# An expert layer's choice chain with second operands in PSUM and lists in groups of eight, and a 16-column fp32 product ahead of both layers' up-projections

## The chip, the cores and the metric

The kernel runs on one core of one Trainium2 chip. The metric is the time of one execution in device microseconds (us), as the median of several runs. A profile is taken of a further execution, whose records give the rows below. Engines are named as in the profile: PE is the matrix engine and PEld its weight loads, DVE the vector engine, ACT the scalar engine, POOL the GpSimd engine, SP the engine that issues most DMAs.

## The reference, cut to what matters

The program is a model of two parts on 256 tokens of width 1024; both parts have mixers and dense layers ahead of what this change touches. The second part ends each of its two layers with an expert layer. For every token, 8 heads score 2 x 128 keys, keep the 16 best of each half, add the two lists pairwise to 256 candidates, keep the best 16 of those, and turn them into a softmax gate. The 8 x 16 = 128 chosen experts of the token are then weighed by their gates.

```python
def peer_ffn(x, w_q, sub_keys, exp_u, exp_v):
    B, T, D = x.shape
    q = (x @ w_q).reshape(B, T, PEER_HEADS, 2, PEER_DKEY // 2)
    s = jnp.einsum('bthcd,hcnd->bthcn', q, sub_keys).astype(F32)
    top_s, top_i = lax.top_k(s, PEER_TOPK)
    cand_s = (top_s[..., 0, :, None] + top_s[..., 1, None, :]).reshape(B, T, PEER_HEADS, -1)
    cand_i = (top_i[..., 0, :, None] * PEER_NKEYS + top_i[..., 1, None, :]).reshape(B, T, PEER_HEADS, -1)
    best_s, pos = lax.top_k(cand_s, PEER_TOPK)
    idx = jnp.take_along_axis(cand_i, pos, axis=-1)
    gate = jax.nn.softmax(best_s, axis=-1)
    ...
    def block(args):
        xb, ib, gb = args
        h = jax.nn.gelu(jnp.einsum('md,mkd->mk', xb, exp_u[ib]).astype(F32), approximate=False)
        coef = (gb * h).astype(xb.dtype)
        return jnp.einsum('mk,mkd->md', coef, exp_v[ib])
```

There are 16,384 experts (`PEER_N_EXPERTS`), 8 heads (`PEER_HEADS`), `PEER_TOPK` is 16, and `PEER_NKEYS` is 128.

## The kernel before

**Order of the work.** Each engine's program is written out by hand, and semaphores order the engines among each other. On DVE the class `Order` issues an instruction and waits for its end (`do(...)`), only issues it (`do.also(...)`), or waits for all issued so far (`do.settle()`).

**Weights.** All weights stream through in tiles of 128 x 2048 fp32. SP loads a tile into a ring (`raw`), ACT rounds it to the fp32r format (`w_hi`, L2176), and DVE (L2453) or POOL (L1634) makes the rest (`w_lo`). A product of such operands is three fp32r products on PE: low-order by high, high by low, high by high. Products of plain fp32 operands are also in the program; each of them takes two passes on PE, which are two records in the trace.

**An expert layer.** Every expert is computed for every token, and the gates, which are zero for experts not chosen, are applied afterwards. The layer's steps on PE are these:

- The scores: 16 plain fp32 products of 256 columns (L1982). ACT copies them to SBUF (L2319).
- In layer 0 alone `lead_in(7)`, one fp32 transposition of the identity matrix (L1697) into bank 7, whose result nobody reads.
- `hidden(p)` for p = 0 to 23: the up-projections of pairs of expert tiles, 48 fp32r products of 256 columns each (L2017), 1152 products in all.
- Six transpositions of `sel` (L2062), which holds the chosen indices and the gates. PE waits for `sel_ready` ahead of them.
- `hidden(24)` to `hidden(47)`; from pair 25 to pair 46 64 groups of gate products (L1998, four plain fp32 products of 128 columns each) stand between the fp32r products.
- Down-projections (`output`, L2044, L2045, L2049, 512 columns), then `lead_in(7)` again, then `hidden(48)` to `hidden(63)` (768 products), then the remaining down-projections.

While PE runs pairs 0 to 23, DVE does `choose(t)` for the two halves of the tokens. It makes 16 lists of the best 16 (`top16`: maximum of eight, their indices, replace, maximum of eight, their indices, L2745 to L2757) out of `ss`, which lies within `hid`, casts their indices (L2765), adds the lists pairwise (L2769), makes 8 lists of the best 16 out of the sums, and looks up the chosen indices with an indicator over 16 positions: compare with a row of counting numbers in PSUM bank 0 (L2786), multiply by the indices (L2788), sum (L2789). Then ACT takes the exponential (L2382; it does that behind the gelu of pair 21), and DVE sums (L2841), inverts (L2842) and multiplies (L2844), which gives `sel_ready`. In the same stretch POOL makes `w_lo` of tiles 2 to 24.

The multiplication of the lookup has both operands in SBUF, and the comparison ahead of it has one in PSUM:

```python
for c in range(2):
    do(V.tensor_tensor(hot.rearrange("p h k a -> p (h k) a"), bcast(posf[:, c, :].unsqueeze(2), [P, PH * PK, PK]),
                       bcast(psum[0][:, 0:PK].unsqueeze(1), [P, PH * PK, PK]), ALU.is_equal))
    do(V.tensor_tensor(hot, hot, bcast(tf[:, :, c, :].unsqueeze(2), [P, PH, PK, PK]), ALU.mult))
```

Of the kernel before, what the change touches and what calls it, by code (L numbers as in the profile page):

```python
# [6 lines left out]
F32 = mybir.dt.float32  # L7
F32R = mybir.dt.float32r
U32 = mybir.dt.uint32
ALU = mybir.AluOpType  # L10
# [3 lines left out]
P = 128  # L14
D = 1024
S = 256
TT = S // P
# [96 lines left out]
KEYS, PH, PK = 128, 8, 16  # L114
# [53 lines left out]
def expert_at(q):  # L168

    if q < HELD or EXPERT_PAIRS <= q < EXPERT_PAIRS + EARLY:  # L170
        n = q if q < HELD else q - EARLY
        return "hidden", n, n if n < PAIRS else n + PAIRS
    n = q - HELD if q < EXPERT_PAIRS else q - EXPERT_PAIRS
    return "output", n, n + PAIRS if n < PAIRS else n + 2 * PAIRS
# [1168 lines left out]
def second_block(nc, ctx, m, base, erows, ecols, lora_w, side_w, keys, ln_rows, consts_b, spill, out):  # L1343

    raw, w_hi, w_lo, x, act_hi, act_lo, ident, psum = m.raw, m.w_hi, m.w_lo, m.x, m.act_hi, m.act_lo, m.ident, m.psum
    raw_loaded, hi_ready, lo_ready, tile_used = m.raw_loaded, m.hi_ready, m.lo_ready, m.tile_used
    V, A = nc.vector, nc.scalar
    total = base + TILES_B

    def sb(name, shape, dt=F32, stack=ctx):  # L1350
        return stack.enter_context(nc.sbuf_tensor(name, shape, dt))

    def sem(name):
        return ctx.enter_context(nc.semaphore(name))
# [118 lines left out]
    ss = tuple(pairs_of(32 + 4 * t, 4).rearrange("p j s -> p (j s)").rearrange("p (c n) -> p c n", n=KEYS) for t in range(TT))  # L1473
    pq, keys_sb = pairs_of(40, 4), pairs_of(44, 4)
    hot = pq.rearrange("p h s -> p (h s)").rearrange("p (h k a) -> p h k a", h=PH, k=PK)

    late = pairs_of(0, EARLY).rearrange("p j s -> p (j s)").rearrange("p (s j t) -> p s j t", s=SETS, j=LATE_J)
    ijg = sb("ijg", [P, 3, S], F32, peer)
    gating = ExitStack()
# [4 lines left out]
    choosing = ExitStack()  # L1484
    tops = sb("tops", [P, 2 * PH, PK], F32, choosing)
    topi = sb("topi", [P, 2 * PH, PK], U32, choosing)
    topf = sb("topf", [P, 2 * PH, PK], F32, choosing)
    best = sb("best", [P, TT, PH, PK], F32, choosing)
    pos = sb("pos", [P, PH, PK], U32, choosing)
    posab = sb("posab", [P, 2, PH * PK], U32, choosing)  # L1490
    posf = sb("posf", [P, 2, PH * PK], F32, choosing)
    sel = sb("sel", [P, TT, 3, PH * PK], F32, choosing)
    gsum = sb("gsum", [P, TT * PH], F32, choosing)
    choosing.close()
    summing = ExitStack()
    c_hi = sb("c_hi", [P, 2, 2 * S], F32R, summing)
# [35 lines left out]
    iota_ready = sem("iota_ready")  # L1532
# [17 lines left out]
    s_done, s_read = sem("s_done"), sem("s_read")  # L1550
# [129 lines left out]
    def _(pe):  # L1680
        mm = nc.tensor.matmul
# [13 lines left out]
        def lead_in(bank):  # L1695

            nc.tensor.transpose(psum[bank][:, 0:P], ident, ident)  # L1697
# [86 lines left out]
        for f in range(FT):  # L1784
            last = mm(psum[6 + f // 2][:, (f % 2) * S:(f % 2 + 1) * S], lora[W2[0], f * P:(f + 1) * P], side_t[W2[0], 0, :],
                      start=True, stop=True)
# [14 lines left out]
        for e in range(2):  # L1801
            for t in range(TT):
                for g in range(GP):
                    es = slice(e * GDK, (e + 1) * GDK)
                    last = mm(psum[4 + e][:, (t * GP + g) * P:(t * GP + g + 1) * P], kin[es, g, HALVES[t]], qin[es, g, HALVES[t]],
                              start=True, stop=True)
# [39 lines left out]
        for t in range(TT):  # L1846
            for g in range(GP):
                for c in range(CH):
                    if t or c:
                        mm(psum[6 + t][:, g * S:(g + 1) * S], qz[:, c, g, HALVES[t]], state[:, t * CH + c, g, :],  # L1850
                           start=g == 0 and c == (0 if t else 1), stop=False)
# [48 lines left out]
        for t in range(TT):  # L1900
            by_dve(f"d{LEVELS - 1}", t)
            for f in range(FT):
                for e in range(2):
                    hs, es = slice((2 * f + e) * RN, (2 * f + e + 1) * RN), slice(e * RN, (e + 1) * RN)
                    for c, cs in enumerate(chunks):
                        mm(psum[4 * t][cs, hs], lrk[cs, t, e, f, 0, :], nat["v"][cs, t, hs], start=True, stop=True)
                        last = mm(psum[4 * t + 2 + c][es, f * CHUNK_T:(f + 1) * CHUNK_T], nat["a"][cs, t, hs], dt_[cs, t, e, f, :],
                                  start=True, stop=True)
# [29 lines left out]
        for n in range(CHUNKS):  # L1938
            t, c = n // CH, n % CH
# [34 lines left out]
        def peer_layer(layer, split):  # L1974
# [5 lines left out]
            for t in range(TT):  # L1980
                for h in range(PH):
                    last = mm(psum[4 * (1 - t) + h // 2][:, (h % 2) * 2 * KEYS:(h % 2 + 1) * 2 * KEYS], pq[:, h, HALVES[t]], keys_sb[:, h, :],  # L1982
                              start=True, stop=True)
# [67 lines left out]
                        last.then_inc(half_done, 1)  # L2051
                last.then_inc(tile_used, 1)

            if layer == 0:
                lead_in(7)
            for p in range(HELD):
                hidden(p)
                if p == SELECTED:
# [11 lines left out]
            for o in range(EARLY, EXPERT_PAIRS):  # L2070
                output(o)

        peer_layer(0, 8)


# [16 lines left out]
        for t in range(TT):  # L2092
# [3 lines left out]
            n = (t + 1) * P  # L2096
# [64 lines left out]
        natural("oout", 0, (1,))  # L2161
        natural("oout", 1, half=half_done)
        peer_layer(1, 16)


# [277 lines left out]
    def _(dve):  # L2443
        do = Order(dve, dve_own)

        def bcast(ap, shape):
            return ap.broadcast_to(shape)
# [116 lines left out]
        r, k = rkv[:, 0, :, :], rkv[:, 1, :, :]  # L2564
# [143 lines left out]
        for n in range(CHUNKS):  # L2708
            t, c = n // CH, n % CH
# [27 lines left out]
        def peer_layer(layer, t0):  # L2737
# [4 lines left out]
            def top16(streams):  # L2742

                for vals, top, _ in streams:
                    do.also(V.max(top[:, 0:8], vals))  # L2745
                do.settle()
                for vals, top, idx in streams:
                    do.also(V.max_index(idx[:, 0:8], top[:, 0:8], vals))  # L2748
                do.settle()
                for vals, top, _ in streams:  # L2750
                    do.also(V.match_replace(out=vals, in_to_replace=top[:, 0:8], in_values=vals, imm_value=-3e38))  # L2751
                do.settle()
                for vals, top, _ in streams:
                    do.also(V.max(top[:, 8:16], vals))
                do.settle()
                for vals, top, idx in streams:
                    do.also(V.max_index(idx[:, 8:16], top[:, 8:16], vals))  # L2757
                do.settle()

            def choose(t):  # L2760

                dve.wait_ge(s_read, 2 * layer + t + 1)
                for n in range(0, 2 * PH, 2):
                    top16([(ss[t][:, c, :], tops[:, c, :], topi[:, c, :]) for c in (n, n + 1)])
                do(V.tensor_copy(topf[:, :, :], topi[:, :, :]))  # L2765
                cand = ss[t][:, :, :].rearrange("p (h c) n -> p h (c n)", h=PH)
                for h in range(0, PH, 2):
                    for i in (h, h + 1):
                        do.also(V.tensor_tensor(cand[:, i, :].rearrange("p (a b) -> p a b", a=PK), bcast(tops[:, 2 * i, :].unsqueeze(2), [P, PK, PK]),  # L2769
                                                bcast(tops[:, 2 * i + 1, :].unsqueeze(1), [P, PK, PK]), ALU.add))  # L2770
                    do.settle()
                    top16([(cand[:, i, :], best[:, t, i, :], pos[:, i, :]) for i in (h, h + 1)])

                do(V.tensor_copy(gsum[:, 0:PH], best[:, t, :, 0]))
                do(V.tensor_tensor(best[:, t, :, :], best[:, t, :, :], bcast(gsum[:, 0:PH].unsqueeze(2), [P, PH, PK]), ALU.subtract),
                   best_ready if t else None)

                pf = pos[:, :, :].rearrange("p h k -> p (h k)")
                do.also(V.tensor_scalar(posab[:, 0, :], pf, 4, None, ALU.logical_shift_right))
                do(V.tensor_scalar(posab[:, 1, :], pf, PK - 1, None, ALU.bitwise_and))  # L2780
                do(V.tensor_copy(posf[:, :, :], posab[:, :, :]))
                tf = topf[:, :, :].rearrange("p (h c) k -> p h c k", c=2)
                dve.wait_ge(s_read, 2 * layer + 2)
                dve.wait_ge(iota_ready, layer + 1)
                for c in range(2):
                    do(V.tensor_tensor(hot.rearrange("p h k a -> p (h k) a"), bcast(posf[:, c, :].unsqueeze(2), [P, PH * PK, PK]),  # L2786
                                       bcast(psum[0][:, 0:PK].unsqueeze(1), [P, PH * PK, PK]), ALU.is_equal))
                    do(V.tensor_tensor(hot, hot, bcast(tf[:, :, c, :].unsqueeze(2), [P, PH, PK, PK]), ALU.mult))  # L2788
                    do(V.reduce_sum(sel[:, t, c, :], hot.rearrange("p h k a -> p (h k) a"), AXX))  # L2789
# [48 lines left out]
            for t in range(TT):  # L2838
                choose(t)
# [10 lines left out]
            for q in range(FIRST_GATED - 1, 2 * EXPERT_PAIRS):  # L2850
                kind, n, _ = expert_at(q)
# [168 lines left out]
def program(nc, x_in, weights, rows, cols, bgate, p_t, w_pe, final_row, identity, consts_a, erows, ecols, lora_w, side_w, keys, ln_rows,  # L3020
            consts_b, out):
    ctx = ExitStack()
    with ctx:
        m = Common(nc, ctx, weights)
        spill = nc.dram_tensor("spill", (SETS, P, LATE_J * SET_T), F32, kind="Internal").ap()
        first_block(nc, ctx, m, x_in, rows, cols, bgate, p_t, w_pe, final_row, identity, consts_a)
        second_block(nc, ctx, m, LAYERS * TILES_A, erows, ecols, lora_w, side_w, keys, ln_rows, consts_b, spill, out)
# [161 lines left out]
```

## Time and profile before

| what | value |
| --- | --- |
| time, median of 3 runs | 3286.3 us (3285.39 to 3286.97) |
| profiled execution, its own time | 3277.86 us |
| its span, first to last instruction | 3276.1 us |
| mean granted clock of PE in it | 0.991 |
| busy share of the span: PE, PEld, DVE, ACT, POOL | 97%, 86%, 66%, 46%, 15% |
| share of the chain that ended last: PE, DVE, ACT, issue | 44%, 13%, 2%, 1% |

The profiled execution is 8.4 us shorter than the median of the runs. A busy share is an average over the whole span: the records of consecutive products on PE overlap, and idle time shows where they leave a gap. The chain that ended last is followed back from the last instruction; the profile gives the shares of those engines alone, so they do not add up to 100%.

### The profile page before, as it was taken

The numbers are of one execution on the slowest core, as the hardware profiler recorded it, in microseconds if no ns is written. First come the engines' busy times: TensorE is split into PE (matmuls) and PEld (weight loads), VectorE is DVE, ScalarE is ACT, GpSimd is POOL, SyncE is SP. The second block draws the span as 40 slices with busy tenths as digits, with TensorE's granted clock in tenths as the row PEclk, the third lists the DMA queues.
The fourth block names the chain that finished last, engine by engine and source line by source line (L and its number), as shares of the span: only waits on it lengthen the run. The fifth ranks groups of instructions, "written<-read, shape, count | busy, mean of one in ns | idle before, by whom it ended". The sixth has DMA issues, their size and how long they took to land.

```text
span 3276.1 us, 49484 instructions
## 1 busy us (share of the span) xinstructions
PE 3177.3 (97%) x20649; PEld 2808.9 (86%) x20649; DVE 2158.1 (66%) x3111; ACT 1499.7 (46%) x1717; POOL 504.6 (15%) x278
## 2 busy tenths in 40 slices
PE   8999999999999999989999999999999999999998
PEld 7797889797978897877999989888769999989887
DVE  5775665577766655685987755555677977655555
ACT  6444454464444544612444444444344444444443
POOL 0000000000000000010776600000003766300000
PEclk9999999999999999999999999999999999999999
DMA  5454645444545454303444475555424444565553
GB/s 214 164 191 164 217 174 189 166 155 167 199 165 211 178 194 172 129 28 116 171 165 154 152 254 200 193 192 193 167 90 155 170 165 155 203 223 193 193 193 126
DMA packets 87657, 565.12 MB, mean 173 GB/s; under 512 B 10193, under 2 KB 10209, under 8 KB 23569
## 3 DMA queue, kind: packets, MB, share of 16 engines
q1 hardware_dynamic: 80496, 534.81, 45.3%
q0 software_dynamic: 6944, 27.21, 2.6%
q8 instruction: 163, 2.67, 0.3%
q14 instruction: 54, 0.43, 0.0%
HBM read 552.54 MB, written 9.44 MB: 172 GB/s over the span
## 4 chain that ended last, share of the span: by engine, by line
PE 44%; DVE 13%; ACT 2%; issue 1%; DVEq 0%; ACTq 0%
PE bank L2017 13%; PE bank L2045 7%; PE bank L2044 7%; PE bank L2049 7%; PE bank L1998 3%; DVE hid L2788 1%; DVE hid L2751 1%; PE bank L1715 1%; PE bank L1716 1%; PE bank L1741 1%; PE bank L1721 1%; PE bank L1742 1%; DVE topi L2748 1%; DVE topi L2757 1%; PE bank L1749 1%
## 5 line engine op out<-in xcount | busy, mean ns | idle before, releaser
L2176 ACT ACTIVATE w_hi<-raw 128x2048 fp32r<-128x2048 f32 x291 | 557.9, 1917 | 740.6 <-PE bank L2049 376.8
L2453 DVE TENSOR_TENSOR w_lo<-raw,w_hi 128x2048 fp32r<-128x2048 f32 x222 | 508.7, 2292 | 537.6 <-ACT w_hi L2176 536.7
L994 DVE TENSOR_TENSOR w_lo<-raw,w_hi 128x2048 fp32r<-128x2048 f32 x200 | 458.1, 2292 | 332.3 <-ACT w_hi L755 330.9
L755 ACT ACTIVATE w_hi<-raw 128x2048 fp32r<-128x2048 f32 x201 | 385.0, 1917 | 449.4 <-PE bank L525 316.6
L2017 PE MATMUL bank<-act_hi,w_hi 128*128 128x256 f32 x2048 | 493.1, 283 | 0.0
L2017 PE MATMUL bank<-act_lo,w_hi 128*128 128x256 f32 x2048 | 488.5, 281 | 0.0
L2045 PE MATMUL bank<-w_hi,c_lo 128*128 128x512 f32 x1024 | 398.7, 389 | 0.0
L2044 PE MATMUL bank<-w_hi,c_hi 128*128 128x512 f32 x1024 | 398.7, 389 | 0.0
L2017 PEld LDWEIGHTS bank<-act_hi,w_hi 128*128 128x128 f32 x2048 | 386.6, 189 | 0.3
L2017 PEld LDWEIGHTS bank<-act_lo,w_hi 128*128 128x128 f32 x2048 | 386.5, 189 | 0.0
L1634 POOL TENSOR_TENSOR w_lo<-raw,w_hi 128x2048 fp32r<-128x2048 f32 x70 | 333.2, 4765 | 336.2 <-ACT w_hi L2176 175.8
L2017 PE MATMUL bank<-act_hi,w_lo 128*128 128x256 f32 x2048 | 258.2, 279 | 0.0
L2049 PE MATMUL bank<-w_lo,c_hi 128*128 128x512 f32 x1024 | 253.4, 389 | 0.0
L542 PE MATMUL bank<-act_hi,w_hi 128*128 128x256 f32 x1024 | 240.5, 280 | 7.5 <-DVE act_lo L1040 7.5
L2017 PEld LDWEIGHTS bank<-act_hi,w_lo 128*128 128x128 f32 x2048 | 246.6, 188 | 0.0
L543 PE MATMUL bank<-act_lo,w_hi 128*128 128x256 f32 x1024 | 239.0, 279 | 0.0
L487 PE MATMUL bank<-w_hi,act_hi 128*128 128x512 f32 x576 | 234.1, 406 | 3.4 <-DVE act_lo L1040 3.4
L488 PE MATMUL bank<-w_hi,act_lo 128*128 128x512 f32 x576 | 227.4, 395 | 0.0
L2044 PEld LDWEIGHTS bank<-w_hi,c_hi 128*128 128x128 f32 x1024 | 192.2, 188 | 40.5 <-issue 0.3
L2045 PEld LDWEIGHTS bank<-w_hi,c_lo 128*128 128x128 f32 x1024 | 192.2, 188 | 40.2
L2049 PEld LDWEIGHTS bank<-w_lo,c_hi 128*128 128x128 f32 x1024 | 192.2, 188 | 39.9
L487 PE MATMUL bank<-w_hi,mix_hi 128*128 128x512 f32 x512 | 200.6, 392 | 2.1 <-DVE mix_lo L1048 2.1
(511 smaller groups left out, 5287.1 us busy)
## 6 DMA issues: line engine op xcount, KB each, us to landing
raw<-weights SPq DMA_DIRECT2D x492, 1024.0 KB, 4.8
row<-rows POOLq DMA_DIRECT2D x48, 256.0 KB, 4.3
spill<-staged SPq DMA_DIRECT2D x32, 256.0 KB, 2.9
hid<-spill SPq DMA_DIRECT2D x32, 256.0 KB, 4.9
y<-w_pe POOLq DMA_DIRECT2D x2, 1024.0 KB, 5.0
ln_row_mix<-ln_rows POOLq DMA_DIRECT2D x4, 512.0 KB, 5.0
hid<-keys POOLq DMA_DIRECT2D x2, 1024.0 KB, 6.2
ln_row_ffn<-ln_rows POOLq DMA_DIRECT2D x4, 512.0 KB, 7.6
```

Source lines behind the costliest of these rows:

```text
L487: nc.tensor.matmul(dst, lh, rh, start=first, stop=False)
L542: nc.tensor.matmul(dst, w_hi[:, k % SPLIT, ws], hi[:, ki, :], start=ki == 0 and f % 2 == 0, stop=False)
L543: nc.tensor.matmul(dst, w_hi[:, k % SPLIT, ws], lo[:, ki, :], start=False, stop=False)
L755: nc.scalar.activation(w_hi[:, k % SPLIT, :], raw[:, k % RAW, :], ACT.Copy).then_inc(hi_ready, 1)
L994: nc.vector.tensor_tensor(w_lo[:, k % SPLIT, :], raw[:, k % RAW, :], w_hi[:, k % SPLIT, :].bitcast(F32), ALU.subtract).then_inc(lo_ready, 1)
L1634: nc.gpsimd.tensor_tensor(lo_of(k), raw[:, k % RAW, :], hi_of(k).bitcast(F32), ALU.subtract).then_inc(lo_pool, 1)
L2017: ins = mm(psum[4 + p % 2][:, jj * S:(jj + 1) * S], of[:, ws], by[:, kk_, :], **marks)
L2044: mm(psum[2 * t + c][:, :], c_hi[:, o % 2, cs], wh[:, ws], start=begin and jj == 0, stop=False)
L2045: mm(psum[2 * t + c][:, :], c_lo[:, o % 2, cs], wh[:, ws], start=False, stop=False)
L2049: last = mm(psum[2 * t + c][:, :], c_hi[:, o % 2, cs], wl[:, ws], start=False, stop=end and jj == 1)
L2176: A.activation(hi_of(k), raw[:, k % RAW, :], ACT.Copy).then_inc(hi_ready, 1)
L2453: V.tensor_tensor(lo_of(k), raw[:, k % RAW, :], hi_of(k).bitcast(F32), ALU.subtract).then_inc(lo_ready, 1)
```

## The change

Two things are changed. In `choose`, the lists are made in groups of eight instead of two, the cast indices `topf` and the small array `gsum` move from SBUF into PSUM bank 0 behind the counting numbers, and a new copy `second` of the lists, in PSUM bank 1, gives the second operand of the pairwise sums. The wait for the counting numbers moves ahead of the cast, and the wait for the second half of the scores goes, since the counting numbers are written after them. On PE, a plain fp32 product of the identity matrix with its first 16 columns into bank 7, whose result nobody reads, stands ahead of `hidden(0)` in both layers; the transposition that stood there in layer 0 goes.

```diff
--- before.py
+++ after.py
@@ -1474,6 +1474,9 @@
     pq, keys_sb = pairs_of(40, 4), pairs_of(44, 4)
     hot = pq.rearrange("p h s -> p (h s)").rearrange("p (h k a) -> p h k a", h=PH, k=PK)
 
+    topf = psum[0][:, KEYS:KEYS + 2 * PH * PK].rearrange("p (c k) -> p c k", k=PK)
+    gsum = psum[0][:, KEYS + 2 * PH * PK:KEYS + 2 * PH * PK + TT * PH]
+    second = psum[1][:, 0:2 * PH * PK].rearrange("p (c k) -> p c k", k=PK)
     late = pairs_of(0, EARLY).rearrange("p j s -> p (j s)").rearrange("p (s j t) -> p s j t", s=SETS, j=LATE_J)
     ijg = sb("ijg", [P, 3, S], F32, peer)
     gating = ExitStack()
@@ -1484,13 +1487,11 @@
     choosing = ExitStack()
     tops = sb("tops", [P, 2 * PH, PK], F32, choosing)
     topi = sb("topi", [P, 2 * PH, PK], U32, choosing)
-    topf = sb("topf", [P, 2 * PH, PK], F32, choosing)
     best = sb("best", [P, TT, PH, PK], F32, choosing)
     pos = sb("pos", [P, PH, PK], U32, choosing)
     posab = sb("posab", [P, 2, PH * PK], U32, choosing)
     posf = sb("posf", [P, 2, PH * PK], F32, choosing)
     sel = sb("sel", [P, TT, 3, PH * PK], F32, choosing)
-    gsum = sb("gsum", [P, TT * PH], F32, choosing)
     choosing.close()
     summing = ExitStack()
     c_hi = sb("c_hi", [P, 2, 2 * S], F32R, summing)
@@ -2051,8 +2052,7 @@
                         last.then_inc(half_done, 1)
                 last.then_inc(tile_used, 1)
 
-            if layer == 0:
-                lead_in(7)
+            mm(psum[7][:, 0:16], ident, ident[:, 0:16], start=True, stop=True)
             for p in range(HELD):
                 hidden(p)
                 if p == SELECTED:
@@ -2760,16 +2760,17 @@
             def choose(t):
 
                 dve.wait_ge(s_read, 2 * layer + t + 1)
-                for n in range(0, 2 * PH, 2):
-                    top16([(ss[t][:, c, :], tops[:, c, :], topi[:, c, :]) for c in (n, n + 1)])
-                do(V.tensor_copy(topf[:, :, :], topi[:, :, :]))
+                for n in range(0, 2 * PH, PH):
+                    top16([(ss[t][:, c, :], tops[:, c, :], topi[:, c, :]) for c in range(n, n + PH)])
+                dve.wait_ge(iota_ready, layer + 1)
+                do.also(V.tensor_copy(topf[:, :, :], topi[:, :, :]))
+                do(V.tensor_copy(second[:, :, :], tops[:, :, :]))
                 cand = ss[t][:, :, :].rearrange("p (h c) n -> p h (c n)", h=PH)
-                for h in range(0, PH, 2):
-                    for i in (h, h + 1):
-                        do.also(V.tensor_tensor(cand[:, i, :].rearrange("p (a b) -> p a b", a=PK), bcast(tops[:, 2 * i, :].unsqueeze(2), [P, PK, PK]),
-                                                bcast(tops[:, 2 * i + 1, :].unsqueeze(1), [P, PK, PK]), ALU.add))
-                    do.settle()
-                    top16([(cand[:, i, :], best[:, t, i, :], pos[:, i, :]) for i in (h, h + 1)])
+                for i in range(PH):
+                    do.also(V.tensor_tensor(cand[:, i, :].rearrange("p (a b) -> p a b", a=PK), bcast(tops[:, 2 * i, :].unsqueeze(2), [P, PK, PK]),
+                                            bcast(second[:, 2 * i + 1, :].unsqueeze(1), [P, PK, PK]), ALU.add))
+                do.settle()
+                top16([(cand[:, i, :], best[:, t, i, :], pos[:, i, :]) for i in range(PH)])
 
                 do(V.tensor_copy(gsum[:, 0:PH], best[:, t, :, 0]))
                 do(V.tensor_tensor(best[:, t, :, :], best[:, t, :, :], bcast(gsum[:, 0:PH].unsqueeze(2), [P, PH, PK]), ALU.subtract),
@@ -2780,8 +2781,6 @@
                 do(V.tensor_scalar(posab[:, 1, :], pf, PK - 1, None, ALU.bitwise_and))
                 do(V.tensor_copy(posf[:, :, :], posab[:, :, :]))
                 tf = topf[:, :, :].rearrange("p (h c) k -> p h c k", c=2)
-                dve.wait_ge(s_read, 2 * layer + 2)
-                dve.wait_ge(iota_ready, layer + 1)
                 for c in range(2):
                     do(V.tensor_tensor(hot.rearrange("p h k a -> p (h k) a"), bcast(posf[:, c, :].unsqueeze(2), [P, PH * PK, PK]),
                                        bcast(psum[0][:, 0:PK].unsqueeze(1), [P, PH * PK, PK]), ALU.is_equal))
```

On DVE, this is the choice of the first half of the tokens, before, from the last lists of the scores to the first of the sums (`tops`, `topi` and `best`, `pos` are values and indices of the lists, `hid` holds scores and sums, `x2` is a run of two alike):

```order
L2745 MAX tops<-hid 128x8 x2
L2748 MAX_INDEX topi<-tops,hid 128x8 x2
L2751 MATCH_REPLACE hid<-tops,hid 128x128 x2
L2754 MAX tops<-hid 128x8 x2
L2757 MAX_INDEX topi<-tops,hid 128x8 x2
L2765 CAST topf<-topi 128x256
L2769 TENSOR_TENSOR hid<-tops 128x256 x2
L2745 MAX best<-hid 128x8 x2
L2748 MAX_INDEX pos<-best,hid 128x8 x2
```

And after the change, on DVE at the same place and on to the lookup (`bank` is an operand or result in PSUM):

```order
L2745 MAX tops<-hid 128x8 x8
L2748 MAX_INDEX topi<-tops,hid 128x8 x8
L2751 MATCH_REPLACE hid<-tops,hid 128x128 x8
L2754 MAX tops<-hid 128x8 x8
L2757 MAX_INDEX topi<-tops,hid 128x8 x8
L2766 CAST bank<-topi 128x256
L2767 COPY bank<-tops 128x256
L2770 TENSOR_TENSOR hid<-tops,bank 128x256 x8
L2745 MAX best<-hid 128x8 x8
...
L2785 TENSOR_TENSOR hid<-posf,bank 128x2048
L2787 TENSOR_TENSOR hid<-hid,bank 128x2048
L2788 TENSOR_REDUCE sel<-hid 128x128
```

Runs of two alike have become runs of eight, the sums stand ahead of all their lists, one copy is new, and the multiplication of the lookup (L2788 before, L2787 after) has an operand in PSUM. Between two runs stands a wait of DVE for its own work.

On PE, this is the way from the last scores to the up-projections in layer 0, before (the number behind `bank` is that of the PSUM bank):

```order
L1982 MATMUL bank1<-hid 128x256 x2
L1982 MATMUL bank2<-hid 128x256 x2
L1982 MATMUL bank3<-hid 128x256 x2
L1697 MATMUL bank7<-lead 128x128
L2017 MATMUL bank4<-act_hi,w_hi 128x256
L2017 MATMUL bank4<-act_lo,w_hi 128x256
```

In layer 1 before, the same rows stand without the one of L1697. After the change both layers read so on PE:

```order
L1983 MATMUL bank1<-hid 128x256 x2
L1983 MATMUL bank2<-hid 128x256 x2
L1983 MATMUL bank3<-hid 128x256 x2
L2055 MATMUL bank7<-lead 128x16
L2018 MATMUL bank4<-act_hi,w_hi 128x256
L2018 MATMUL bank4<-act_lo,w_hi 128x256
```

The product of 16 columns follows the scores' products directly, and the up-projections follow it. No instruction of ACT, POOL or SP moves.

## Rows read from the trace of the kernel before

**Rows 1.** The page's fourth part, the chain that ended last, by engine.
```profile
PE 44%; DVE 13%; ACT 2%; issue 1%; DVEq 0%; ACTq 0%
```
**Rows 2.** Waits of PE: line, what it waited for: us in total, times, longest.
```profile
PE bank L2062 <- DVE sel L2844: 4.4, 2, 2.2
```
**Rows 3.** Timeline of PE around the transpositions of both layers: start, us, ..., [idle before].
```profile
1694.74 2.05 PE L2017 MATMUL bank<-act_hi,w_lo 128*128 128x256 f32 x16
1698.97 0.88 PE L2062 MATMUL bank<-lead,sel 128*128 128x128 f32 x6 [2.19 <-DVE sel L2844]
...
2636.79 0.87 PE L2062 MATMUL bank<-lead,sel 128*128 128x128 f32 x6 [2.20 <-DVE sel L2844]
```
**Rows 4.** Windows, L2017 alone: stretch, length, PE and PEld busy, clock, DMA share, GB/s.
```profile
1560.86:1696.80 135.94, 135.92 (x1152) 135.72 (x1152) 1.00 0.49 175
1977.95:2065.05 87.10, 87.10 (x768) 87.10 (x768) 1.00 0.54 194
2498.56:2634.60 136.04, 136.03 (x1152) 135.80 (x1152) 1.00 0.49 176
2915.58:3002.65 87.07, 87.07 (x768) 87.07 (x768) 1.00 0.54 194
```
**Rows 5.** Timeline of PE in layer 0, pairs with gate groups.
```profile
1759.24 2.05 PE L2017 MATMUL bank<-act_hi,w_lo 128*128 128x256 f32 x16
...
1766.40 1.06 PE L1998 MATMUL bank<-hot_j,hot_i 128*128 128x128 f32 x8
...
1767.53 1.98 PE L2017 MATMUL bank<-act_hi,w_lo 128*128 128x256 f32 x16
```
**Rows 6.** Windows of PE in the first part, ahead of and behind L617 to L619, twice.
```profile
39.33:50.21 10.88, 10.88 (x98) 1.00 0.28 98
50.80:62.18 11.38, 11.38 (x98) 1.00 0.53 186
677.62:688.86 11.24, 11.24 (x97) 1.00 0.26 93
689.45:700.43 10.98, 10.98 (x98) 1.00 0.55 191
```
**Rows 7.** Timeline of PE at L618 and L619, products of 4 columns.
```profile
50.35 0.36 PE L618 MATMUL bank<-gl,const_a 128*128 128x4 f32 x2
50.58 0.36 PE L619 MATMUL bank<-gl,const_a 128*128 128x4 f32 x2
```
**Rows 8.** Groups of DVE from 1560 to 1699 us, shapes apart: busy, mean ns.
```profile
L2788 DVE TENSOR_TENSOR hid<-hid,topf 128x2048 f32<-128x2048 f32 x4 | 22.5, 5624 | 0.1
L2786 DVE TENSOR_TENSOR hid<-posf,bank 128x2048 f32<-128x2048 f32 x4 | 9.2, 2288 | 0.1
```
**Rows 9.** Timeline of DVE and of POOL, second lookup of the first half.
```profile
1619.87 6.63 DVE L2788 TENSOR_TENSOR hid<-hid,topf 128x2048 f32<-128x2048 f32 x1
...
1614.08 10.27 POOL L1634 TENSOR_TENSOR w_lo<-raw,w_hi 128x2048 fp32r<-128x2048 f32 x2 [1.03 <-ACT w_hi L2176]
```
**Rows 10.** Timeline of DVE at the first lists of layer 0.
```profile
1560.69 0.28 DVE L2748 FIND_INDEX8 topi<-tops,hid 128x8 uint32<-128x128 f32 x1
...
1560.95 0.28 DVE L2748 FIND_INDEX8 topi<-tops,hid 128x8 uint32<-128x128 f32 x1
...
1561.35 0.28 DVE L2751 MATCH_REPLACE8 hid<-tops,hid 128x128 f32<-128x128 f32 x1
```
**Rows 11.** Timeline of ACT at the exponential, and of DVE behind it.
```profile
1689.29 0.42 ACT L2382 ACTIVATE best<-best 128x256 f32<-128x256 f32 x1
...
1696.68 0.42 DVE L2841 TENSOR_REDUCE gsum<-best 128x16 f32<-128x256 f32 x1
1697.14 0.25 DVE L2842 RECIPROCAL gsum<-gsum 128x16 f32<-128x16 f32 x1
1697.43 1.82 DVE L2844 TENSOR_TENSOR sel<-best,gsum 128x128 f32<-128x128 f32 x2
```
**Rows 12.** Timeline of ACT and of POOL, one tile of the up-projections.
```profile
1606.43 1.92 ACT L2176 ACTIVATE w_hi<-raw 128x2048 fp32r<-128x2048 f32 x1 [3.25 <-PE bank L2017]
...
1608.42 4.62 POOL L1634 TENSOR_TENSOR w_lo<-raw,w_hi 128x2048 fp32r<-128x2048 f32 x1 [1.03 <-ACT w_hi L2176]
```
**Rows 13.** Windows of PE, products of 512 columns: L1715 ff., then the down-projections.
```profile
1317.11:1328.31 11.20, 11.20 (x50) 1.00 0.15 63
2065.09:2326.40 261.31, 261.31 (x1153) 1.00 0.54 193
```

## The prediction

> **What bounds the kernel now.** I read the chain that ended last first: PE has 44% of the span, DVE 13% [rows 1]. The reader is to see that PE's stream sets the time, with DVE on it at certain places. So two questions matter: does PE wait for the choice, and how fast does its stream go while the choice runs?
>
> The list of PE's waits answers the first: the transpositions of `sel` (L2062) waited twice, once a layer, 4.4 us in total [rows 2]. The timeline gives the price. The last 16 products ahead of them start at 1694.74 us; at 118 ns each (worked out below) the next could start at 1694.74 + 1.89 = 1696.63, and starts at 1698.97: **2.35 us lost**. Layer 1 waited as long [rows 3], so 4.7 us in both.
>
> Windows cut at the up-projections answer the second [rows 4]. Pairs 0 to 23 take 135.94 us for 1152 products, 118.0 ns each; pairs 48 to 63 take 87.10 us for 768, 113.4 ns each. It is the same line with the same shapes, the granted clock is 1.00 of 2.4 GHz in both, no wait lies inside, and the stretch with the *higher* DMA share is the quicker one. Layer 1 repeats both numbers. So the stream has **two paces**, 4.6 ns apart. At the quicker one, pairs 0 to 23 would take 1152 x 87.10 / 768 = 130.65 us, 5.3 us less in layer 0 and 5.4 in layer 1.
>
> What picks the pace? Between two gate groups, 16 equal products read 2.05 us; three groups on, they read 1.98 [rows 5]. Per product the difference of 0.07 us is 4.4 ns, the same two paces. The other groups read alike: every group of four plain fp32 products turns the pace over. A second place says it in both directions. Ahead of three plain products of 4 columns, 96 products take 10.88 us, behind them 11.38; later, with the same three products, 11.24 and then 10.98 [rows 6] (the counts of 97 and 98 include neighbours' ends). So plain fp32 products turn the pace, narrow ones too, from slow to fast as well as back. The transposition ahead of pair 0 in layer 0 does nothing of the kind: layer 1 has none and has the same pace [rows 4].
>
> **The change, part by part.**
>
> *The 16-column product.* Its own time is near the step from L618 to L619, 0.23 us [rows 7]; those have 4 columns, and 12 more columns in two passes can add little. Two of them cost 0.46. The transposition that goes is worth between nothing and the same 0.23; I take 0.11, so **+0.35 us** in all (0.1 to 0.5). Its target, bank 7, has been read by ACT before the up-projections start, and the next writer of that bank is far behind, so it waits for nothing.
>
> What it does to the pace is not in the trace: nowhere does one narrow product follow a run of wide ones. The bounds are no effect (the run of 17 turns the pace once, as the run of 16 did) and one turn of its own, from slow to fast, for all of pairs 0 to 23: 5.3 + 5.4 = **10.7 us**. I take the turn. [...] Both layers enter from the same pace behind the same 16 products, so they should go together.
>
> *DVE's chain.* It must become shorter, or the pace gains nothing: at the quick pace PE reaches the transpositions 5.3 to 5.4 us earlier, so `sel` must come 2.35 + 5.4 = 7.75 us earlier per layer.
>
> The multiplication of the lookup, with two SBUF operands, takes 5624 ns, while the comparison of the same size with one PSUM operand takes 2288 [rows 8]. What it loses is seen beside POOL: the one at 1619.87 ends at 1626.50, that is 2.15 us, one undisturbed run, behind the end of POOL's pair of subtractions at 1624.35 [rows 9]. It waits while POOL works. The changed one has one operand in PSUM, like the comparison, which starts in the same stretches and is not held. So it should take 2.29: 4 x (5.62 - 2.29) = **13.3 us less** per layer. The pairwise sums, the cast and the gate's multiplication go the same way, but for less, and one copy is added; I count them at zero.
>
> The groups of eight take away waits of DVE for itself: 65 per half (40 + 1 + 24) become 17 (10 + 1 + 1 + 5), so 96 fewer per layer. Inside a run the next index search starts 0.26 us behind the last; across a wait the next instruction starts 0.40 behind [rows 10]. That is 0.14 each, **13 us** per layer. The Trainium skill, "VectorE: DVE Perf Modes", section "The DRAIN you can't avoid", speaks against this: eight copies took the same time with a semaphore after each as with one after the last. By it the groups would save nothing, and the chain would be 13.3 us shorter by the operands alone. The rows here show 0.14 us a wait for other instructions; no run here has yet decided it.
>
> The chain gets 13 to 26 us shorter, and needs 7.75. So **the whole wait goes, 4.7 us**, at either pace. What is then late next is the gate: ACT takes the exponential behind pair 21, ending at 1689.71, and DVE's four instructions behind it take 2.5 us as they stand (1696.68 to 1699.25) [rows 11]. Pair 21 ends at 1560.86 + 22 x 48 x 0.118 = 1685.47, so `sel` is complete 6.7 us behind it at most; PE works at pairs 22 and 23 for 10.9 us at the quick pace. No wait is left.
>
> *Weights at the quicker pace.* A tile would be used up in 48 x 113.4 ns = 5.44 us instead of 5.66. POOL needs 4.62 of those. From ACT's start at 1606.43 to POOL's end at 1613.04 a tile takes 6.6 us [rows 12]; PE needs the low part 48 + 32 products behind, 9.07 us. That leaves about 2.4 us. The DMAs already feed the quick pace in pairs 48 to 63, at 194 GB/s [rows 4].
>
> *The rest costs nothing.* ACT, POOL and SP issue what they issued. The wait for the counting numbers stands earlier, but ACT writes them right behind the scores, and the cast stands behind all lists of a half.
>
> **The sum**, against the profiled execution's 3277.86: -4.7 + 0.35 - 10.7 = -15.05, so **3262.8 us**. That execution lies 8.4 us under the median, so **3271.2 us** (-0.46%) on the median's scale. About 0.2%, 6.6 us, is what a measurement of this kernel can tell from no change.
>
> **The rivals.**
>
> *The pace stays slow.* The product is one more in the run, and the run still turns the pace once. For it: three, four and sixteen products each turn it once, whether the number is odd or even. Against it: layer 0 and 1 entered by different rows with the same result, so the entry has a definite phase to be shifted. It gives -4.7 + 0.35 = -4.35: 3281.9, no change that can be told. [...]
>
> *Only one layer turns.* 3281.9 - 5.35 = 3276.6.
>
> *A wait in place of the pace.* If the chain does not shorten, PE comes earlier at the quick pace and waits 2.35 + 5.4 per layer: only +0.35 remains, 3286.7. It decides from a chain less than 7.75 us shorter. Against it stand two independent savings, 13 us each.
>
> *Slower.* The product could leave PE in a third pace. Products of 512 columns show a spread wider than the one above: 48 of them in 11.20 us are 233.3 ns each (two neighbours' ends are in the count), 1152 in 261.31 are 226.8 [rows 13]. At 6.5 ns more for 2304 products it costs +15.0: 3286.3 - 4.35 + 15.0 = 3296.9. It decides from +4.8 ns per product, where the gain of the wait is used up and 0.2% is lost. Against it: products of 256 columns show two values only [rows 4 to 6].
>
> **How the numbers follow.** Both layers quick 0.62; slow in both 0.26; one layer 0.05; a wait in place of it 0.03; third pace 0.04. The predicted time is that of the first. Its own range is 3269.5 to 3274: the product's cost (0.2), and pairs 24 and 25 after the transpositions, which may stand at either pace (72 products x 4.6 ns = 0.3 a layer), and a median that moves by 1 us. The range goes on to the slow case with its spread, 3283.0, since 0.26 is more than may be left out. Faster by over 0.2% (under 3279.7) has the first and the third case, less a little for a drift of the median: 0.65. Slower is the third pace: 0.04. The rest, 0.31, is the same.
>
> **What would show it.** After the change, the windows of pairs 0 to 23 should read about 130.7 us in both layers (136 if the pace stays). The wait of the transpositions for `sel` should be gone from PE's list. The multiplication of the lookup should read about 2290 ns with POOL still at work, and the step across a run's end should still be 0.40 while there are fewer of them. Pairs 48 to 63 should stay at 87.1 us. The prediction is wrong if the product leaves the stream at 118 ns, if a wait on weights appears in pairs 0 to 23, or if later stretches (gates, down-projections) enter at another pace than before.

## The result, and the profile after

| | time |
| --- | --- |
| after, median of 5 runs | 3268.56 us (3266.11 to 3271.41) |
| before, median of 5 runs | 3286.3 us (3283.65 to 3290.96) |
| ratio after to before | 0.9945, 95% interval 0.9930 to 0.9959 |
| profiled execution after | 3271.41 us, span 3269.6 us |

The change makes the kernel 0.55% faster, 17.7 us by the medians. Forecast were 15.05 us, which lies in the interval (13 to 23 us), but the median lies 0.9 us below the range. The two profiled executions are only 6.45 us apart. So the profile has to say two things: whether the steps happened, and why the profiled executions are 6 us apart where the medians are 18 apart and 15 were forecast.

The first line is the chain that ended last, by engine, of the changed kernel; it answers to [rows 1].

```profile
PE 53%; DVE 5%; ACT 1%; issue 1%; DVEq 0%; ACTq 0%
```

DVE has fallen from 13% to 5%. Two pieces of the same chain (start, us, what) show that the choice is no longer on it: pairs 0 to 23 stand on it as one piece of PE in each layer.

```profile
1567.86 130.66 PE bank L2018 x1152
...
2499.17 130.68 PE bank L2018 x1152
```

The timeline of PE at the transpositions of both layers (start, us, ...) answers to [rows 3]:

```profile
1696.54 1.98 PE L2018 MATMUL bank<-act_hi,w_lo 128*128 128x256 f32 x16
1698.36 0.82 PE L2062 MATMUL bank<-lead,sel 128*128 128x128 f32 x6
...
2627.87 1.98 PE L2018 MATMUL bank<-act_hi,w_lo 128*128 128x256 f32 x16
2629.68 0.49 PE L2062 MATMUL bank<-lead,sel 128*128 128x128 f32 x3
```

The transpositions start where the 16 products leave off, 16 x 0.113 us behind their start, with no wait named. The windows of the up-projections (stretch, length, PE and PEld busy, clock, DMA share, GB/s) answer to [rows 4]:

```profile
1567.71:1698.24 130.53, 130.53 (x1151) 130.53 (x1152) 1.00 0.51 181
1977.30:2064.40 87.10, 87.10 (x768) 87.10 (x768) 1.00 0.55 194
2499.02:2629.57 130.55, 130.55 (x1152) 130.55 (x1152) 1.00 0.51 181
2908.95:2996.05 87.10, 87.10 (x768) 87.10 (x768) 1.00 0.54 194
```

Pairs 0 to 23 run at the quick pace, 113.3 ns, in both layers. But look at the start of the first: 1567.71 us, where the kernel before was at 1560.86. The first score was reached at 1560.59 us, where it was 1553.85 before, and the program up to there is the same. This execution lost 6.7 us ahead of the change, which is why the profiled executions are so close.

The groups of DVE in the choice (busy, mean ns, idle before) answer to [rows 8]:

```profile
L2787 DVE TENSOR_TENSOR hid<-hid,bank 128x2048 f32<-128x2048 f32 x4 | 9.2, 2288 | 0.1
L2785 DVE TENSOR_TENSOR hid<-posf,bank 128x2048 f32<-128x2048 f32 x4 | 9.1, 2287 | 0.1
```

The multiplication of the lookup takes 2288 ns instead of 5624. From the first list's maximum to the last lookup's sum the chain takes 109.4 us; before it took 136.6.

### The profile page after: what moved, and what is told of

It reads as the page before. It is cut to its first block, busy times and chain, and to the rows that moved or that the text cites. A ratio compares the mean times of both kernels' runs of the same rounds, so it can differ in the third digit from the quotient of the medians.

```text
span 3269.6 us, 49493 instructions
## 1 busy us (share of the span) xinstructions
PE 3174.8 (97%) x20652; PEld 2806.1 (86%) x20652; DVE 2109.2 (65%) x3115; ACT 1499.3 (46%) x1717; POOL 494.3 (15%) x278
## 4 chain that ended last, share of the span: by engine, by line
PE 53%; DVE 5%; ACT 1%; issue 1%; DVEq 0%; ACTq 0%
PE bank L2018 22%; PE bank L2046 7%; PE bank L2050 7%; PE bank L2045 7%; PE bank L1999 4%; PE bank L1742 1%; PE bank L1716 1%; PE bank L1717 1%; PE bank L1743 1%; PE bank L1722 1%; PE bank L1750 1%; ACT w_hi L2176 1%; DVE w_lo L2453 0%; PE bank L1983 0%; DVE ymix L2674 0%
## 5 line engine op out<-in xcount | busy, mean ns | idle before, releaser
L2018 PEld LDWEIGHTS bank<-act_hi,w_hi 128*128 128x128 f32 x2048 | 385.5, 188 | 0.2
L1635 POOL TENSOR_TENSOR w_lo<-raw,w_hi 128x2048 fp32r<-128x2048 f32 x70 | 322.9, 4618 | 336.7 <-ACT w_hi L2176 174.2
L542 PEld LDWEIGHTS bank<-act_hi,w_hi 128*128 128x128 f32 x1024 | 196.7, 192 | 8.9 <-issue 8.5
```

Source lines behind the costliest of these rows:

```text
L542: nc.tensor.matmul(dst, w_hi[:, k % SPLIT, ws], hi[:, ki, :], start=ki == 0 and f % 2 == 0, stop=False)
L1635: nc.gpsimd.tensor_tensor(lo_of(k), raw[:, k % RAW, :], hi_of(k).bitcast(F32), ALU.subtract).then_inc(lo_pool, 1)
L2018: ins = mm(psum[4 + p % 2][:, jj * S:(jj + 1) * S], of[:, ws], by[:, kk_, :], **marks)
```

## The experiments

In all of them "the chain" is that stretch on DVE, and "pairs" are pairs 0 to 23. A ratio is that to the kernel before in the same comparison. A fence of edits shows only the lines that matter, `...` marks what is left out. Where no median is named, the time is that of one execution; such times spread by more than 10 us for reasons ahead of the change, so there the windows count.

**The choice alone.** In place of the product stands what stood there before.

```diff
-            mm(psum[7][:, 0:16], ident, ident[:, 0:16], start=True, stop=True)
+            if layer == 0:
+                lead_in(7)
```

> The new choice chain alone; in place of the 16-column product stands what stood there before (the transposition in layer 0, nothing in layer 1). If the product is what turns the pace: pairs 0 to 23 stay at 136 us (118.0 ns each) in both layers, PE's wait for sel (2.35 us a layer) is gone, so -4.7 us, about 3281.6, ratio 0.9986. If the choice itself changes the pace (other memories, other times on DVE), the pairs take 130.7 us without the product and the time is as with the whole change, ratio 0.995.

Median 3275.59 us (11 runs, 3266.43 to 3282.75), ratio 0.9967 (0.9953 to 0.9981). The windows of the up-projections:

```profile
1572.69:1708.33 135.64, 135.64 (x1151) 135.64 (x1152) 1.00 0.50 175
2506.03:2641.78 135.75, 135.75 (x1152) 135.72 (x1152) 1.00 0.49 176
```

The pace stays slow and PE waits no more: the choice takes the wait away and does not turn the pace. The time fell by 8.7 us, though, and the interval leaves 4.7 out. So taking the wait away is worth more than its 2.35 us a layer.

**The product alone**, with the old choice.

```diff
-            if layer == 0:
-                lead_in(7)
+            mm(psum[7][:, 0:16], ident, ident[:, 0:16], start=True, stop=True)
```

> The 16-column product alone, with the old choice chain. If the two parts are independent: pairs 0 to 23 take 130.7 us in both layers, PE then waits 2.35 + 5.4 = 7.75 us a layer for sel, and only the product's +0.35 us remains, about 3286.7, ratio 1.0001. If the old chain in turn ends earlier when PE is quicker (POOL and DVE get out of each other's way sooner), the wait is shorter than 7 us and up to 10 us are gained, ratio down to 0.997. If the product needs the new chain to turn the pace, the pairs stay at 136 us.

Median 3293.14 us (12 runs), ratio 1.0024 (1.0010 to 1.0037): slower. The pairs take 130.5 us in both layers, and the list of PE's waits and the windows of PE behind the first transpositions say where they went:

```profile
PE bank L2061 <- DVE sel L2843: 16.8, 2, 8.4
```

```profile
1701.50:1704.00 2.50, 2.50 (x12) 0.50 0.00 0
1704.00:1707.00 3.00, 3.00 (x25) 0.88 0.63 180
1707.00:1710.00 3.00, 3.00 (x29) 1.00 0.40 169
```

PE waits 8.56 us a layer, and behind the wait the granted clock is 0.50, the 1.2 GHz level, for the first 2.5 us, and below 1.00 for 3 us more. So this wait costs its length and then a stretch at half clock. The hope that the old chain might get shorter beside a quicker PE was wrong: it took 139.0 us. In both layers pairs 48 to 63 also ran at the slow pace, 90.4 us where they took 87.0 before, 3.4 us more a layer; why is open.

**The operands alone**: the whole change, but lists in groups of two.

```diff
-                for n in range(0, 2 * PH, PH):
-                    top16([(ss[t][:, c, :], tops[:, c, :], topi[:, c, :]) for c in range(n, n + PH)])
+                for n in range(0, 2 * PH, 2):
+                    top16([(ss[t][:, c, :], tops[:, c, :], topi[:, c, :]) for c in (n, n + 1)])
...
-                for i in range(PH):
+                for h in range(0, PH, 2):
+                    for i in (h, h + 1):
```

> The product and the operands in PSUM, with the lists still in groups of two. The chain from the first list's maximum to the last lookup's sum took 136.6 us before and 109.4 with the whole change, 27.2 less. Held multiplications (13.3 us a layer) by my terms: the chain is about 13 to 14 us shorter than before, 122 to 123 us, the multiplication takes 2.29 us, PE does not wait for sel, and the time is that of the whole change, ratio 0.995. If the groups cost nothing a wait, as the rule on semaphores has it, the chain is about 109 us already here.

Median 3266.78 us (5 runs), ratio 0.9939 (0.9917 to 0.9961): the time of the whole change. The chain takes 121.2 us; the timeline of DVE shows its end and the slack:

```profile
1682.65 2.29 DVE L2789 TENSOR_REDUCE sel<-hid 128x128 f32<-128x2048 f32 x1
1688.90 0.43 DVE L2841 TENSOR_REDUCE bank<-best 128x16 f32<-128x256 f32 x1 [3.96 <-ACT best L2382]
```

DVE already waits for the exponential here. The groups of eight shorten the chain by another 11.8 us (121.2 to 109.4), 0.12 us for each of 96 waits, and gain no time that can be told.

**The groups alone**: product and groups of eight, all operands in SBUF as before. The edit is shown against the whole change.

```diff
-    topf = psum[0][:, KEYS:KEYS + 2 * PH * PK].rearrange("p (c k) -> p c k", k=PK)
-    gsum = psum[0][:, KEYS + 2 * PH * PK:KEYS + 2 * PH * PK + TT * PH]
-    second = psum[1][:, 0:2 * PH * PK].rearrange("p (c k) -> p c k", k=PK)
...
-                                            bcast(second[:, 2 * i + 1, :].unsqueeze(1), [P, PK, PK]), ALU.add))
+                                            bcast(tops[:, 2 * i + 1, :].unsqueeze(1), [P, PK, PK]), ALU.add))
```

> The product and the lists in groups of eight, with all operands in SBUF as before. If a wait of DVE for itself costs 0.14 us: 96 fewer a layer make the chain about 13 us shorter, 122 to 124 us, the multiplication is still held by POOL (5.6 us), PE does not wait for sel, time as with the whole change, ratio 0.995. If a wait costs nothing, as the rule on semaphores has it, the chain stays at 136 us, PE at the quick pace waits 7.75 us a layer, and the time is that of before, ratio 1.000.

Median 3309.26 us (6 runs), ratio 1.0065 (1.0044 to 1.0087). Both expectations missed: the chain took 146.3 us, 7.4 *more* than with groups of two (the product alone). The groups of DVE, shapes apart:

```profile
L2786 DVE TENSOR_TENSOR hid<-hid,topf 128x2048 f32<-128x2048 f32 x4 | 20.0, 5004 | 0.1
L2767 DVE TENSOR_TENSOR hid<-tops 128x256 f32<-128x256 f32 x16 | 18.8, 1246 | 0.1
...
L2764 DVE CAST topf<-topi 128x256 f32<-128x256 uint32 x2 | 6.8, 3384 | 0.1
...
L2779 DVE CAST posf<-posab 128x256 f32<-128x256 uint32 x2 | 4.9, 2441 | 0.1
L2772 DVE COPY gsum<-best 128x8 f32<-128x8 f32 x2 | 4.6, 2302 | 0.1
```

With the whole change these five took 9.2, 5.5, 0.9, 0.6 and 0.3 us; with the product alone, in groups of two, 18.3, 6.9, 4.0, 0.6 and 1.3. So against groups of two the additions alone lost 12 us. Two of them, and POOL's subtractions beside them, in layer 0:

```profile
1588.42 4.86 DVE L2767 TENSOR_TENSOR hid<-tops 128x256 f32<-128x256 f32 x1
1593.54 4.84 DVE L2767 TENSOR_TENSOR hid<-tops 128x256 f32<-128x256 f32 x1
...
1588.27 4.72 POOL L1634 TENSOR_TENSOR w_lo<-raw,w_hi 128x2048 fp32r<-128x2048 f32 x1 [1.05 <-ACT w_hi L2175]
1593.43 4.67 POOL L1634 TENSOR_TENSOR w_lo<-raw,w_hi 128x2048 fp32r<-128x2048 f32 x1 [0.44 <-ACT w_hi L2175]
```

Each of the two starts 0.1 to 0.2 us after a subtraction has started and ends 0.3 us behind its end; an addition that meets none takes 0.42 us. The cast to `posf`, L2779 here, has the same SBUF operands in all three kernels and took 0.6, 0.6 and 4.9 us, so where an instruction lands in POOL's cycle counts beside its operands. Here the instructions landed where it cost more than 96 waits saved; whether another grouping would land better was not tried.

**Where the rest of the 17.7 us comes from: the kernel before, twice more**, unchanged.

> The kernel before, unchanged, for a second profiled execution. 27 timed executions of it lie between 3277 and 3295 us, where those of the whole change lie within 3266 to 3271; the profiled one took 3277.86, at the lower end. If PE's wait for sel sometimes lets the granted clock fall (it stayed at 1.00 in the first profile): a wait of about 2.35 us a layer, but windows below 1.00 behind the transpositions in one or both layers, some us a layer. If instead the spread comes from ahead of the expert layers or from the pace at their entry: windows of 1.00 behind the transpositions, and pair 0 is reached later than at 1560.86 us, or pairs 0 to 23 take 130.7 instead of 135.9 us.

> The same once more, for a third profiled execution of the kernel before, with the same two readings: a clock below 1.00 behind the transpositions of sel, or another arrival at pair 0 and another pace there.

They took 3294.34 and 3288.82 us, one execution each. In the first, pairs took 135.6 and 135.8 us and the waits were 2.36 us, all as before. What differs stands behind the wait, and later. Windows of PE behind the wait, first in this execution, then in the first profile of the same kernel:

```profile
1706.50:1709.00 2.50, 2.50 (x13) 0.57 0.50 177
1709.00:1712.00 3.00, 3.00 (x23) 0.79 0.93 380
1712.00:1715.00 3.00, 3.00 (x29) 1.00 0.41 172
```

```profile
1699.00:1701.50 2.50, 2.50 (x22) 1.00 0.57 213
1701.50:1704.50 3.00, 3.00 (x29) 1.00 1.00 360
```

The same wait let the clock fall in one execution and not in the other. From the transpositions to the first gate group it is 10.5 us instead of 8.9, 1.6 us a layer. Later in the same execution pairs 48 to 63 of layer 0 ran at the slow pace and those of layer 1 at the quick one; in the first profile both took 87.0 us:

```profile
1987.14:2077.56 90.42, 90.42 (x768) 90.42 (x768) 1.00 0.53 187
2931.95:3018.97 87.02, 87.02 (x767) 87.02 (x768) 1.00 0.55 194
```

The second one shows the same 90.42 us in layer 0, and brought a surprise, in the windows of its up-projections and the list of waits:

```profile
1563.67:1694.21 130.54, 130.54 (x1151) 130.54 (x1152) 1.00 0.52 181
2507.75:2643.50 135.75, 135.75 (x1151) 135.72 (x1152) 1.00 0.50 175
```

```profile
PE bank L2062 <- DVE sel L2844: 10.6, 2, 8.4
```

Layer 0 entered at the **quick** pace, with the transposition and no product ahead of it, and lost the gain to a wait of 8.56 us and a clock that fell. So the pace at entry is not settled by the program alone.

**Two products.**

```diff
-            mm(psum[7][:, 0:16], ident, ident[:, 0:16], start=True, stop=True)
+            for _ in range(2):
+                mm(psum[7][:, 0:16], ident, ident[:, 0:16], start=True, stop=True)
```

> The whole change with two 16-column products in a row instead of one. If each product turns the pace: two turns, pairs 0 to 23 back at 136 us in both layers, but no wait for sel. If what counts is that the run ends in a narrow product: 130.7 us as with one. The second product itself costs 0.23 us a layer.

3269.8 us. The windows: quick in one layer, slow in the other. Neither expectation holds.

```profile
1562.41:1692.96 130.55, 130.54 (x1151) 130.55 (x1152) 1.00 0.50 180
2493.14:2628.79 135.65, 135.65 (x1152) 135.65 (x1152) 1.00 0.49 174
```

**A wide product.**

```diff
-            mm(psum[7][:, 0:16], ident, ident[:, 0:16], start=True, stop=True)
+            mm(psum[7][:, 0:256].rearrange("p (k s) -> p k s", k=2), ident, wide_ident[:, 0:2, :], start=True, stop=True)
```

> The whole change with a plain fp32 product of 256 columns in place of that of 16, so that 17 products of the scores' shape stand in a row. If the width matters (a narrow product shifts the phase by another amount): 136 us, as behind the 16 products of before. If any further product would turn the pace: 130.7 us.

3275.16 us, and mixed again, the other way round:

```profile
1568.81:1704.55 135.74, 135.74 (x1151) 135.71 (x1152) 1.00 0.50 175
2503.28:2633.93 130.65, 130.65 (x1152) 130.62 (x1152) 1.00 0.51 180
```

**The transposition in both layers**: `lead_in(7)` in place of the product.

> The new choice, with the transposition of 128 columns ahead of pair 0 in both layers in place of the 16-column product. Behind the scores alone, or with the transposition in layer 0, seven entries in eight were slow so far. If the transposition leaves the pace as it finds it: mostly 136 us. If any short instruction there makes the entry quick: 130.7 us in both.

3282.56 us, slow in both, 135.65 us each.

**4 columns, and 128**, by `psum[7][:, 0:4]` with `ident[:, 0:4]`, and by `psum[7][:, 0:128]` with `ident[:, 0:128]`.

> The whole change with 4 columns in place of 16. The passes of products of 4 and 128 columns step by the same 0.11 us in the profiles so far. If what counts is the step of the two passes: quick in both layers, 130.7 us, as in all eight entries with 16 columns. If it is the number of columns: any pace.

> The whole change with 128 columns in place of 16. By the step of the passes (0.11 us as with 16): quick in both layers, 130.7 us. If the narrowness counts, or the time between the last weight load and the first product of the stream: slow in one or both.

3267.98 and 3264.47 us; all four windows are quick, 130.53 to 130.55 us. So one product of any of these three widths was followed by the quick pace.

**The whole change once more**, unchanged.

> The whole change once more, timed beside the kernel before. If the product sets the pace reliably: 130.7 us in both layers, no wait for sel, no fall of the clock behind the transpositions, and times within some 3 us of each other, median about 3268, ratio 0.995. If its first result was a lucky draw of paces: a spread like that of the kernel before (18 us) and a ratio nearer to 1.

Median 3263.74 us (6 runs, 3262.21 to 3273.45), ratio 0.9935 (0.9918 to 0.9952). Pairs take 130.54 and 130.53 us, without a wait. The spread is wider than the 3 us expected, 11 us; two of the six runs took 3273 us, and where they lost it is not known.

## Why the prediction was right and where it was wrong

*The product turns the pace: right.* It did so in both layers: cut alike, from the first start to the last, 135.6 and 135.8 us became 130.5 twice, 10.3 us of the 10.7 forecast. One product of 4, 16 or 128 columns was followed by the quick pace in all 14 entries profiled; the scores alone or with the transposition, in 9 of 10 by the slow one. *Its reason was not borne out.* "The entry has a definite phase" was inferred from two entries at one pace. It fell with the second repeat of before, which entered layer 0 quickly, and two products or a wide one gave a mixed result. Nor do plain products turn the pace as strictly as the prediction reads from [rows 5], "every group": of the 128 gate groups in that trace, three leave the pace as it was. One product of up to 128 columns was always followed by the quick pace; by which mechanism was not shown. So the turn came out as forecast, and not for a reason that the runs confirm. Its cost was forecast at 0.35 us: from the first score to pair 0 it is 7.12 us in both layers, 7.01 and 6.79 before, so 0.44.

*The chain: right, in both terms.* Multiplication 13.3 us less, as forecast; groups 11.8 for 13. In all the chain is 27.2 us shorter, a little over the 13 to 26 forecast: the smaller freed operations, counted at zero, gave the rest. The Trainium skill, "VectorE: DVE Perf Modes", section "The DRAIN you can't avoid", would have the groups save nothing, by its eight copies; 121.2 against 109.4 us at equal pace and equal operands decides for the row, 0.12 us a wait. What the forecast missed is that the groups shorten the chain only once the operands are in PSUM. It called them "two independent savings, 13 us each"; without the operands, the groups lengthen the chain.

*The gate and the weights: right.* ACT's exponential ends at 1691.87, DVE's last multiplication at 1693.35, 5.0 us ahead of the transpositions (forecast: 4.2). PE's list names no wait for weights.

*The wait, 4.7 us: mis-sized, and so was the range.* The failed step is "**the whole wait goes, 4.7 us**", read from one execution and carried to the median as a difference of 8.4 us that both kernels would share, with "a median that moves by 1 us". The wait is more than its length, and part of the 8.4 us is of the very stage that the change touches. For pairs 0 to 23, the wait, the way to the first gate group, and pairs 48 to 63, the two layers together take, by the traces:

| execution | pairs 0 to 23 | waits | transpositions to the first gate group | pairs 48 to 63 | sum of both layers |
| --- | --- | --- | --- | --- | --- |
| before, first profile | slow, slow | 2.35, 2.36 | 8.89, 8.89 | 87.0, 87.0 | 468.2 |
| before, second | slow, slow | 2.36, 2.36 | 10.50, 10.51 | 90.4, 87.0 | 474.8 |
| before, third | quick, slow | 8.56, 2.37 | 11.22, 10.49 | 90.4, 87.0 | 476.6 |
| after, first | quick, quick | none | 8.84, 9.14 | 87.0, 87.0 | 453.3 |
| after, second | quick, quick | none | 8.83, 8.84 | 87.0, 87.0 | 453.1 |

Against the mean of the two after, 453.2, and less 0.44 for the product, the change is worth 14.6, 21.2 and 23.0 us, 19.6 on average; the medians say 17.7, and the second comparison 21.4 by its ratio (16 to 27). From the first score of layer 0 to the end of the program, which leaves out what happens ahead, before takes 1722.2, 1731.2 and 1730.4 us and after 1709.0 and 1707.8. The profile shown with the kernel was the cheapest of three: its clock did not fall, and there the 15.05 us forecast are nearly met. In the second, where the waits are as long but the clock fell, the term of 4.7 us measured 11.3: 4.7 of waiting, 3.2 behind the waits, and 3.4 in pairs 48 to 63. The last was seen only with a fall: of the eight layers in which the clock fell behind the wait, six ran pairs 48 to 63 slowly, of the other twenty none; why is open. A layer that enters quickly with the old chain loses more to the wait than it gains. The change takes all of this away, since nothing waits. The choice alone is in keeping: it should then be worth 4.7 to 11.3 us, by execution, and 8.7 were measured.

The 6.45 us between the profiled executions are 13.2 us gained from the first score on, less the 6.7 us lost ahead of it; over the 14 profiles the first score of layer 0 was reached between 1552.6 and 1565.7 us by the same instructions.

*The rivals.* "A wait in place of the pace" is what the product alone does, and its median of 3293.14 us is dearer than the 3286.7 us forecast for it, again with the fall of the clock and slow pairs 48 to 63. The third pace was not seen in pairs 0 to 23.

*Open:* why the clock falls behind one wait of 2.36 us and not behind another; why pairs 48 to 63 are slow in most layers where it fell; why two products behave otherwise than one, and what carries the pace.

## What to carry to other kernels

Price a wait of PE with what follows it: look at the granted clock in the windows behind the wait and at the pace of the stretches that follow, and in more than one execution, before carrying its length to the median. When one execution lies well beside the median, the difference may be of the very stage that the change touches, and a range has to allow for that. Saving waits around an instruction that another engine can hold up did not make the chain cheaper here: free it first, then regroup.

## What the runs showed of the hardware that was not expected

The granted clock read 0.57 and 0.79 in the two windows behind an idle time of PE of 2.2 us, in one execution, and 1.00 in another of the same program; behind 8.4 us idle it read 0.50. Pairs 48 to 63, some 280 us later, ran at the slow pace in six of eight layers with such a fall and in none of twenty without. One fp32 product of 4 to 128 columns ahead of a stream of fp32r products of 256 columns was followed by 113.3 ns a product in 14 entries of 14; two such products, or one of 256 columns, by either pace. DVE casts and copies from SBUF to SBUF were held up beside POOL like operations with two SBUF operands (a cast that took 0.43 us with its result in PSUM took 3.38 on average), while those with an operand or the result in PSUM were not.
